# Routing decisions of a mixture-of-experts layer in three batches of tiles instead of two, and overflow bookkeeping dealt over twenty experts

**Profile.** One profiled execution on the slowest core, in us unless ns is written; L12 is line 12 of the kernel. 1 busy time (PEld: TensorE's weight loads), 2 busy tenths in 40 slices (PEclk: granted clock), 3 DMA queues, 4 the chain that ended last, 5 costly groups with the idle time before them and its releaser, 6 DMA issues. The chain is left out here.

```text
span 1841.4 us, 26008 instructions
## 1 busy us (share of the span) xinstructions
PE 1607.8 (87%) x10704; PEld 1409.2 (77%) x10704; DVE 1280.4 (70%) x1516; ACT 940.7 (51%) x1146; POOL 294.7 (16%) x173
## 2 busy tenths in 40 slices
PE   3579999999979898999797897489999999999950
PEld 2459989998879898988697785378888888888840
DVE  2534277447738577584765446699999999999948
ACT  2624234423534436353302211388888888888833
POOL 0110001100100101010200000125352332323110
PEclk8889999999989999999898998599999999999975
DMA  9821101310111202113343533789999999999975
GB/s 350 304 55 58 44 24 36 110 37 14 61 61 35 75 26 68 33 53 109 131 134 113 202 118 112 252 311 375 372 380 376 381 372 377 358 377 371 376 276 201
DMA packets 186563, 345.98 MB, mean 188 GB/s; under 512 B 16034, under 2 KB 71946, under 8 KB 185356
## 3 DMA queue, kind: packets, MB, share of 16 engines
q1 hardware_dynamic: 170524, 312.37, 47.8%
q0 software_dynamic: 9824, 17.88, 2.6%
q10 hardware_dynamic: 6096, 14.04, 2.0%
HBM read 316.15 MB, written 43.83 MB: 195 GB/s over the span
## 5 line engine op out<-in xcount | busy, mean ns | idle before, releaser
L140 PE MATMUL x_psum_proj<-h_hi,x_w_hi 128*128 128x364 f32 (+1 forms) x1120 | 385.3, 344 | 27.0 <-ACT x_v L785 11.8
L141 PE MATMUL x_psum_proj<-h_lo,x_w_hi 128*128 128x364 f32 (+1 forms) x1120 | 373.4, 333 | 0.0
L142 PE MATMUL x_psum_proj<-h_hi,x_w_lo 128*128 128x364 f32 (+1 forms) x1120 | 373.2, 333 | 0.0
L140 PEld LDWEIGHTS x_psum_proj<-h_hi,x_w_hi 128*128 128x128 f32 x1120 | 215.2, 192 | 36.7 <-ACT x_v L785 12.7
L141 PEld LDWEIGHTS x_psum_proj<-h_lo,x_w_hi 128*128 128x128 f32 x1120 | 215.3, 192 | 2.4 <-issue 0.3
L142 PEld LDWEIGHTS x_psum_proj<-h_hi,x_w_lo 128*128 128x128 f32 x1120 | 215.0, 192 | 0.0
L563 POOL CAST x_w_hi<-x_w 128x1024 fp32r<-128x1024 f32 x44 | 73.1, 1661 | 664.8 <-PE x_psum_proj L142 662.5
L1918 POOL DMA_INDIRECT scratch_y<-e_y,all_tbl x32 | 85.1, 2660 | 384.6 <-ACT e_y L2022 384.6
L1149 DVE TENSOR_REDUCE x_sc<-x_diag 64x64 f32<-64x448 f32 x136 | 126.7, 932 | 1.1
L140 PE MATMUL e_psum_g<-e_g_hi,e_x_hi 128*128 128x512 f32 x256 | 105.6, 413 | 16.8 <-DVE e_x_lo L2150 16.4
L1174 DVE TENSOR_TENSOR x_w_lo<-x_w,x_w_hi 128x1024 fp32r<-128x1024 f32 x52 | 63.4, 1221 | 81.3 <-POOL x_w_hi L563 81.2
(11 more groups left out here) (341 smaller groups left out, 3725.2 us busy)
## 6 DMA issues: line engine op xcount, KB each, us to landing
mg_ring_hi<-in_w_e_gate SPq DMA_DIRECT2D x34, 1024.0 KB, 13.4
mg_ring_lo<-in_w_e_down SPq DMA_DIRECT2D x34, 1024.0 KB, 14.0
mg_ring_hi<-in_w_e_up SPq DMA_DIRECT2D x32, 1024.0 KB, 11.2
mg_ring_lo<-in_w_e_up SPq DMA_DIRECT2D x32, 1024.0 KB, 12.0
mg_ring_lo<-in_w_e_gate SPq DMA_DIRECT2D x30, 1024.0 KB, 13.6
mg_ring_hi<-in_w_e_down SPq DMA_DIRECT2D x30, 1024.0 KB, 13.5
c_w<-in_w_ada SPq DMA_DIRECT2D x12, 2048.0 KB, 15.2
x_w<-in_w_in SPq DMA_DIRECT2D x44, 512.0 KB, 3.9
```

What stands on the lines that cost most here:

```text
L140: nc.tensor.matmul(out, lhs[0], rhs[0], start=start, stop=False)
L141: nc.tensor.matmul(out, lhs[0], rhs[1], start=False, stop=False)
L142: return nc.tensor.matmul(out, lhs[1], rhs[0], start=False, stop=stop)
```

**Timings so far.**

| what | value |
|---|---|
| time, median of 3 runs | 1842.57 us (1841.56 to 1842.63) |
| the profiled execution | 1843.49 us, span 1841.4 us |
| VectorE busy, whole span | 1280.4 us (70%) |
| TensorE busy, whole span | 1607.8 us (87%) |
| last matmul of the projection issued | 1134.85 us into the span |
| last logits kept, then the table done | 1154.31 us, 1166.25 us |
| granted TensorE clock, 1135 to 1145 us and 1145 to 1183 us | 0.76 and 0.50 |
| 128x512 matmul after a wait of 5.38 us at 1771.57 us, and at full clock | 0.63 us and 0.39 us, issued 0.43 and 0.23 us apart |

**Task.**

```python
x = x + g1 * m                                   # residual
h = rms_norm(x, norm_ffn[l]) * (1.0 + sc2) + sh2 # norm
p_group = softmax(xf @ w_rg + b_rg)              # xf: the rows of h
gp, gi = top_k(p_group, 1)
le_sel = take_along_axis((xf @ w_re + b_re).reshape(-1, 4, 8), gi[:, :, None], axis=1)[:, 0]
ve, ie = top_k(softmax(le_sel), 2)
wts = gp * ve / sum(ve)
eid = gi * 8 + ie
# each expert's own rows, gathered: (silu(x @ w_gate[e]) * (x @ w_up[e])) @ w_down[e]
x = x + g2 * sum_over_two(wts * y)
```

**Modification.** The batches become tiles 0 to 3, 4 to 6 and 7 to 8. Batch 0 is chosen in VectorE's turn of tile 4 and weighed and placed in its turn of tile 5; batch 1 in the turns of tiles 7 and 8. On TensorE `rank(0)` stands at the end of the turn of tile 4, `table` of batch 0 at the end of the turn of tile 5, behind that turn's projection of tile 7. The bookkeeping of the expert stage is cut into 19 pieces, which VectorE runs behind the last `low` of experts 1 to 8 and 10 to 20; the scatter of overflow slots moves from experts 1 to 9 to experts 18 to 26.

```diff
-        BATCHES = [(0, 6), (6, NTT)]
+        BATCHES = [(0, 4), (4, 7), (7, NTT)]
 ...
@@ VectorE, router
             for t in range(NTT):
                 residual(t)
                 norm(t)
                 if t:
                     keep_logits(t - 1)
-                if t == first_end:
+                if t == one:
                     choose(0)
-                if t == first_end + 1:
+                if t == one + 1:
                     weigh(0)
-                    for i in range(first_end):
+                    count_tiles(m_before[:, :], one)
+                    for i in range(one):
                         place(i)
                     add_table(0)
+                if t == two:
+                    choose(1)
+                if t == two + 1:
+                    weigh(1)
+                    count_tiles(m_before[:, :], two)
+                    for i in range(one, two - 1):
+                        place(i)
             keep_logits(NT)
-            count_tiles(m_before[:, :], first_end)
-            choose(1)
-            weigh(1)
-            for i in range(first_end, NTT):
-                place(i)
+            place(two - 1)
+            choose(2)
+            reach(dve, hot_ready, len(BATCHES))
             step(V.memset(m_tile[TILES[NT][1]:P, NT, :], 0.0))
             count_tiles(m_all[:, :], NTT)
+            weigh(2)
             add_table(1)
+            for i in range(two, NTT):
+                place(i)
+            add_table(2)
@@ TensorE, router
                 if t == BATCHES[0][1] + 1:
                     for i in range(BATCHES[0][1]):
                         table(i, 0)
-            rank(1)
-            for i in range(BATCHES[0][1], NTT):
+                if t == BATCHES[1][1]:
+                    rank(1)
+            for i in range(*BATCHES[1]):
                 table(i, 1)
+            rank(2)
+            for i in range(*BATCHES[2]):
+                table(i, 2)
@@ GpSimd, experts
-                if e == 1:
+                if e == SLOTS_AT:
                     pool.wait_ge(slots_ready, 1)
 ...
@@ VectorE, experts
-            step(V.tensor_copy(cnt[:, :], p_c[:, 0:NE]))
 ...
+            def bookkeeping(e):
+
+                if e == 1:
+                    dve.wait_ge(counted, 1)
+                    dve.wait_ge(filled, 2)
+                    step(V.tensor_copy(cnt[:, :], p_c[:, 0:NE]))
+                    step(V.tensor_scalar(extra[:, :], cnt[:, :], float(CAP), None, ALU.is_gt))
+                if 2 <= e < 2 + (T - CAP - 1) // P:
+                    step(V.scalar_tensor_tensor(out=extra[:, :], in0=cnt[:, :], scalar=float(CAP + (e - 1) * P), in1=extra[:, :],
+                                                op0=ALU.is_gt, op1=ALU.add))
 ...
+                if e == SLOTS_AT - 1:
+                    V.tensor_copy(dest[:, :], slot[:, :]).then_inc(slots_ready, 1)
 ...
                     low("u", e + 1)
                 hidden_low(e)
                 low("d", e)
+                bookkeeping(e)
```

More of the change, by code:

```diff
@@ L1493, in _ @@
                 keep_turned(t)
-                if t == BATCHES[0][1]:
-                    soft(0)
-            soft(1)
+                for b, (_, tb) in enumerate(BATCHES):
+                    if t == tb:
+                        soft(b)
+            soft(len(BATCHES) - 1)
         @block.vector
@@ L1630, in _ @@
             dve.wait_ge(ready, 6)
-            first_end = BATCHES[0][1]
+            (_, one), (_, two), _ = BATCHES
             for t in range(NTT):
@@ L1750 @@
 EMPTY = 8192
+SLOTS_AT = 18
 def weight_order():
@@ L1945, in _ @@
                     scatter(e - 1)
-                if e == 1:
+                if e == SLOTS_AT:
                     pool.wait_ge(slots_ready, 1)
                     pool.wait_ge(emptied, 16 * (1 + (whole < NSLOT)))
-                if 1 <= e <= NTT:
-                    spare(e - 1)
+                if SLOTS_AT <= e < SLOTS_AT + NTT:
+                    spare(e - SLOTS_AT)
             scatter(NE - 1)
@@ L2108, in experts_of @@
                 return x.unsqueeze(2).broadcast_to([P, NK, NE])
-            dve.wait_ge(counted, 1)
-            dve.wait_ge(filled, 2)
-            step(V.tensor_copy(cnt[:, :], p_c[:, 0:NE]))
[L2114 to L2135, removed]
@@ L2136, in _ @@
-            step(V.tensor_scalar(owner[:, :], owner[:, :], float(NE - 1), None, ALU.min))
-            step(V.tensor_copy(route["owner"][0:1, 0:NOVER], owner[:, :]))
-            V.tensor_copy(route["n_extra"][0:1, 0:1], incl[0:1, NE - 1:NE]).then_inc(listed, 1)
+            def bookkeeping(e):
[7 more added lines that the diff above has]
+                                                op0=ALU.is_gt, op1=ALU.add))
+                if e == 10:
+                    step(V.tensor_tensor_scan(incl[:, :], ones[:, :], extra[:, :], 0.0, ALU.mult, ALU.add))
+                    step(V.tensor_tensor(excl[:, :], incl[:, :], extra[:, :], ALU.subtract))
+                if e == 11:
+                    step(V.tensor_tensor(hot[:, :, :], consts["count"].unsqueeze(1).broadcast_to([P, NK, NE]), experts_of(eid), ALU.is_equal))
+                if e == 12:
+                    step(V.tensor_tensor(hot[:, :, :], hot[:, :, :], excl[:, :].unsqueeze(1).broadcast_to([P, NK, NE]), ALU.mult))
+                if e == 13:
+                    step(V.tensor_reduce(first[:, :], hot[:, :, :], AX.X, ALU.add))
+                if e == 14:
+                    step(V.scalar_tensor_tensor(out=base[:, :], in0=eid, scalar=float(CAP), in1=pos, op0=ALU.mult, op1=ALU.add))
+                    step(V.scalar_tensor_tensor(out=slot[:, :], in0=first[:, :], scalar=float(P), in1=pos, op0=ALU.mult, op1=ALU.add))
+                if e == 15:
+                    step(V.scalar_tensor_tensor(out=slot[:, :], in0=slot[:, :], scalar=float(NE * CAP - CAP), in1=base[:, :],
+                                                op0=ALU.add, op1=ALU.subtract))
+                    step(V.tensor_scalar(over[:, :], pos, float(CAP), None, ALU.is_ge))
+                if e == 16:
+                    step(V.tensor_tensor(slot[:, :], slot[:, :], over[:, :], ALU.mult))
+                    step(V.tensor_tensor(slot[:, :], slot[:, :], base[:, :], ALU.add))
+                if e == SLOTS_AT - 1:
+                    V.tensor_copy(dest[:, :], slot[:, :]).then_inc(slots_ready, 1)
+                if e == SLOTS_AT:
+                    step(V.tensor_tensor(before[:, :, :], incl[0:1, :].unsqueeze(1).broadcast_to([1, NOVER, NE]),
+                                         consts["count"][0:1, 0:NOVER].unsqueeze(2).broadcast_to([1, NOVER, NE]), ALU.is_le))
+                if e == SLOTS_AT + 1:
+                    step(V.tensor_reduce(owner[:, :], before[:, :, :], AX.X, ALU.add))
+                if e == SLOTS_AT + 2:
+                    step(V.tensor_scalar(owner[:, :], owner[:, :], float(NE - 1), None, ALU.min))
+                    step(V.tensor_copy(route["owner"][0:1, 0:NOVER], owner[:, :]))
+                    V.tensor_copy(route["n_extra"][0:1, 0:1], incl[0:1, NE - 1:NE]).then_inc(listed, 1)
```

**After the run.** Run time stayed within half a per cent, up by 0.40%.

The changed kernel took 1849.92 us (median of 7 runs, 1846.71 to 1853.06) against 1841.56 us for the kernel before, run beside it (7 runs). The ratio is 1.0040, with a 95% interval of 1.0025 to 1.0054: by this ratio 7.4 us slower, between 4.6 and 9.9 us (the medians lie 8.4 us apart). Where a change in us stands beside a ratio further down, it is worked out from the ratio in the same way.

What follows compares the result with a forecast made beforehand. The prediction took the router's end and the expert stage, its waits almost wholly over VectorE, to decide. Router +3.5, expert start -4.7 and loop +8.1 gave about +7 us: 1849.5 us, range 1844.0 to 1853.5.

Steps and rivals of the forecast that it cites:

- a router later by 3.5 us: End of the router: delayed tile 6 and projection, partly hidden before, make it end 2 to 4.5 us later, say 3.5.
- a start of the experts sooner by 4.7 us: Start of the expert stage: without the 8.1 us bookkeeping block, x's low part follows ScalarE's x_hi, winning only 4.7 us.
- 8.1 us of bookkeeping paid back in the loop: Experts 1 to 20: pieces before the first hidden step, where VectorE has no gap, cost the full 8.1 us.
- VectorE stands still until TensorE has projected tile 7: Router: batch 0's third placement waits for the first table until about 1122 us; tile 6's residual follows near 1124.
- TensorE then idles about 8 us at tile 6: Router: TensorE turns tile 6 near 1131.5 instead of 1121.51 us, perhaps at lower clock for some 2 us more.
- The projection ends 10 to 12 us later: Router, TensorE: after the hold-up at tile 6, the projection was said to end 10 to 12 us later.
- the old kernel hid part of that: Router: the old last residual waited for placement until 1142.99 us; the new one starts at 1145 to 1148.
- The other side: Router: no table hold-up of tile 6, router 8 us sooner, sum -4.6, 1838 us; faster by over 0.2%: chance 0.07.

**Why the prediction was right.**

The prediction said 1849.5 us, slower, as the sum of a router later by 3.5 us, a start of the experts sooner by 4.7 us, and 8.1 us of bookkeeping paid back in the loop. Measured were 1849.92 us, and a ratio of 1.0040 (1.0025 to 1.0054). The mechanism of each term is borne out. That the time came within 0.4 us is partly luck: the three terms measured in the profiled execution add up to 8.7 us, not 6.9, and single executions of the changed kernel lie between 1846.71 and 1853.06 us.

The main cause, outright: the change put work on VectorE at two places where the next step on the chain of waits stands right behind it. In the router, the placement of the first batch waits 10.92 us for a table that TensorE builds only after the projection of tile 7, and the residual of tile 6 stands behind that wait; with the placement moved behind that residual, one line and the same instructions, the kernel went from 1.0040 to 0.9990 of the time before, 9.2 us less. In the expert loop, the bookkeeping pieces stand ahead of the first step of the hidden layer, for which ScalarE waits; with the dealt bookkeeping alone, the batches left as they were, the kernel took 1.0025 of the time before, and its loop 7.6 us more.

- *VectorE stands still until TensorE has projected tile 7, and the residual of tile 6 comes behind.* Right: a wait of 10.92 us for the table, and the residual 2.1 us behind the first tables.
- *TensorE then idles about 8 us at tile 6 and may come back at the lower clock for some 2 us more.* Right, and dearer than said in this execution: 7.91 us, then transposes of 1.97 instead of 1.03 us and ten matmuls at 0.63 us or more (issued 0.43 us apart, against 0.23 us at full clock: 2.0 us lost in them). From the start of these transposes to the last matmul of the projection it is 16.29 us, 2.9 more than before.
- *The projection ends 10 to 12 us later, and the old kernel hid part of that, since its last residual waited for placement.* Right, and again a little small: 13.0 us later, of which 7.5 were hidden, as the last residual started 8.1 us after the projection's last matmul was issued before and 0.6 us after it now.
- *The router ends 2 to 4.5 us later, say 3.5.* Right way, too small for this execution: 5.0 us. Three executions with the same wait, of three kernels with this order of the router, lost 3.5, 4.3 and 5.0 us. They had 2, 6 and 10 slow matmuls behind it; at 0.2 us each, eight more make 1.6 us, about the spread of 1.5.
- *The start of the experts wins 4.7 us and not 8.1, since the gathered rows come no sooner.* Right: 4.2 us in the changed kernel and 4.6 us with the dealt bookkeeping alone. TensorE waited 5.29 and 4.91 us for those rows, with VectorE free, and 4.88 us before.
- *The 8.1 us come back in full, because VectorE has no gap there.* Right: 7.9 us. The same pieces behind the hidden steps, where VectorE waits 0.40 us per expert for ScalarE, cost 2.0 us in the loop, and the kernel took 1.0015 of the time before instead of 1.0040.
- *The other side: no hold-up, the router ends 8 us sooner, 1838 us.* It did not happen, but the changed order goes part of that way: with the placement a turn later the router ended 5.9 us sooner than before, and the whole kernel took 1841.40 us, 0.9990 of the time before (0.9977 to 1.0004). With the bookkeeping also left as one block it took 1835.37 us, 0.9970 of the time before.

Two terms of the profiled executions were not in the sum. All that stands ahead of the residual of tile 4, which the change does not touch, was 2.9 us faster in the changed kernel's execution, and the last down product had 13 matmuls at 0.63 us or more instead of 7, which cost 1.1 us (its result was copied 7.05 us later than before, its first matmul 5.90 us later). With them -2.9 + 5.0 - 4.2 + 7.9 + 1.1 is 6.9 us, of 7.1 us between the spans.

What stays open is how the 7.4 us divide in the mean. With the three batches alone the kernel was timed at +1.5 us (-0.4 to +3.1), below the 3.5 us that its own trace shows in the router; with the dealt bookkeeping alone at +4.6 us (2.4 to 6.8). The two add up to 6.1 us. Single executions spread by 3 us and more to either side, so these runs don't settle it closer.

**What to carry to other kernels.**

When work of one engine is put into a turn of a loop, look up where the other engine's half of it stands in that engine's own order: a wait with two buffers holds up all that stands behind it, here the residual of the next tile. Work that has a turn to spare belongs behind the steps that feed the next tile. In a loop bound by one engine, a small piece is cheap only where that engine waits for another, as here 2.0 us for 19 pieces; in front of the step that the other one waits for, it costs its full length, however small, as here 7.9 us.

**What the runs showed of the hardware.**

The same wait of TensorE, 7.90 to 7.91 us in three kernels, was followed by 2, 6 and 10 matmuls at 0.63 us or more. In the changed kernel the granted clock was 0.52 from 1129 to 1135 us, nearly the lower level of 1.2 GHz, and 1.00, 2.4 GHz, from 1135 to 1145 us. The Trainium skill, "TensorE: Matmul & The Clock Gate", Part 1, "What's actually happening", says that one kernel shows 6, 11 or 14 slow matmuls at its start from run to run. The trace agrees in kind, behind a wait in the middle of a kernel, though here it is three kernels with one execution each and not one kernel run again. So what a wait of TensorE costs beyond its length is not one number: from the transposes behind the wait to the last matmul of the projection it took 14.76, 15.53 and 16.29 us in the three kernels, and 13.34 us in the kernel before, which did not wait there.
